# The order of the weight chunks in the expert stage of a transformer layer

### What does this kernel compute?

```
def expert_step(acc, inp):
    wg, wu, wd, cw = inp
    hidden = jax.nn.silu(t @ wg) * (t @ wu)
    return acc + cw[:, None].astype(t.dtype) * (hidden @ wd), None
out, _ = lax.scan(expert_step, jnp.zeros_like(t), (w_gate, w_up, w_down, combine.T))
```

### Which lines change?

Gate chunk 2 of the next tile moves from behind the four down chunks to ahead of them. The position in the list decides which engine makes the low part (every fourth is GpSimd's), so GpSimd now makes down chunk 8 where it made 9. VectorE makes the low part of the gated values ahead of the chunk at position 9 instead of 10. The release of the down weights' buffer and of the tile's result (`DOWN_DONE`) follows the last down chunk and so comes one position later.

```diff
-ORDER = ([(c, 0) for c in range(4, 8)] + [(0, 1), (1, 1)] + [(c, 0) for c in range(8, 12)]
-         + [(2, 1), (3, 1)])
+ORDER = ([(c, 0) for c in range(4, 8)] + [(0, 1), (1, 1), (2, 1)] + [(c, 0) for c in range(8, 12)]
+         + [(3, 1)])
...
-                    if p == 10:
+                    if p == 9:
                         hidden_lo(j)
                     lo_chunk(i, s, p, *order[p])
```

### Where does the old version spend its time?

One profiled execution on the slowest core, in us unless ns is written; L12 is line 12 of the kernel. 1 busy time (PEld: TensorE's weight loads), 2 busy tenths in 40 slices (PEclk: granted clock), 3 DMA queues, 4 the chain that ended last, 5 costly groups with the idle time before them and its releaser, 6 DMA issues.

```text
span 1526.2 us, 18838 instructions
## 1 busy us (share of the span) xinstructions
PE 1296.0 (85%) x6336; PEld 1042.2 (68%) x6336; DVE 975.1 (64%) x1237; ACT 709.1 (46%) x936; POOL 645.8 (42%) x462
## 2 busy tenths in 40 slices
PE   3799899997999686685999369999999999999990
PEld 3689788885777586674455347777777777777770
DVE  4588321114444767684111539999999999999973
ACT  5401312113544434423111147777777777777762
POOL 6300000006310426441332226677777777777753
PEclk9799999998999787886999669999999999999995
DMA  9756111104110000004111279989777636354526
GB/s 303 210 177 209 28 43 55 41 27 139 28 29 0 1 1 1 0 0 154 69 65 60 83 273 384 373 275 355 261 223 223 191 96 179 102 172 111 164 41 248
DMA packets 106268, 205.88 MB, mean 135 GB/s; under 512 B 4713, under 2 KB 48841, under 8 KB 106225
## 3 DMA queue, kind: packets, MB, share of 16 engines
q1 hardware_dynamic: 96066, 169.51, 31.4%
q0 software_dynamic: 9488, 33.20, 9.4%
q10 hardware_dynamic: 672, 2.62, 0.5%
HBM read 172.24 MB, written 29.93 MB: 132 GB/s over the span
## 4 chain that ended last, share of the span: by engine, by line
PE 62%; DVE 18%; DMA 8%; issue 8%; ACT 3%; POOL 1%; SPq 0%; DVEq 0%; ACTq 0%; POOLq 0%
PE PS L856 7%; DVE w_lo L1672 5%; PE PS L899 5%; PE PS L897 5%; PE PS L898 5%; PE PS L672 4%; PE PS L673 4%; PE PS L674 4%; DMA wg<-in_expert_w_gate 4%; PE PS L918 4%; PE PS L702 3%; PE PS L913 3%; PE PS L914 3%; PE PS L726 3%; DVE ada_sum L1265 2%
## 5 line engine op out<-in xcount | busy, mean ns | idle before, releaser
L897 PE MATMUL PS<-w_hi,XT_hi 128*128 128x512 f32 x496 | 201.2, 406 | 6.9 <-DVE w_lo L1672 5.4
L899 PE MATMUL PS<-w_hi,XT_lo 128*128 128x512 f32 x496 | 195.6, 394 | 0.0
L898 PE MATMUL PS<-w_lo,XT_hi 128*128 128x512 f32 x496 | 195.2, 393 | 0.0
L1672 DVE TENSOR_TENSOR w_lo<-wg,w_hi 128x1024 fp32r<-128x1024 f32 x93 | 187.5, 2044 | 9.9 <-ACT w_hi L1188 7.8
L1188 ACT ACTIVATE w_hi<-wu 128x1024 fp32r<-128x1024 f32 x124 | 131.5, 1062 | 78.1 <-PE PS L918 69.6
L1992 POOL TENSOR_TENSOR w_lo<-wu,w_hi 128x1024 fp32r<-128x1024 f32 x31 | 104.2, 3363 | 115.2 <-ACT w_hi L1188 115.2
L1672 DVE TENSOR_TENSOR w_lo<-wd,w_hi 128x1024 fp32r<-128x1024 f32 x93 | 149.6, 1635 | 1.5 <-ACT w_hi L1188 1.5
L1188 ACT ACTIVATE w_hi<-wg 128x1024 fp32r<-128x1024 f32 x124 | 124.5, 1058 | 24.1 <-DMA wg<-in_expert_w_gate 21.4
L1188 ACT ACTIVATE w_hi<-wd 128x1024 fp32r<-128x1024 f32 x124 | 123.9, 1062 | 0.6
L1833 POOL MEMSET head_ms<- 128x32 f32 x1 | 0.1, 124 | 288.0 <-DVE PT L1320 288.0
L765 PE MATMUL PS<-gk,ke 128*128 128x128 f32 x672 | 90.1, 301 | 29.9 <-ACT ke L1112 22.7
(11 more groups left out here) (335 smaller groups left out, 2770.4 us busy)
## 6 DMA issues: line engine op xcount, KB each, us to landing
wg<-in_expert_w_gate SPq DMA_DIRECT2D x16, 2048.0 KB, 12.7
wu<-in_expert_w_up SPq DMA_DIRECT2D x16, 2048.0 KB, 13.2
wd<-in_expert_w_down SPq DMA_DIRECT2D x16, 2048.0 KB, 10.6
ada<-in_w_ada SPq DMA_DIRECT2D x16, 1024.0 KB, 5.3
w_t<-in_w_in SPq DMA_DIRECT2D x17, 512.0 KB, 3.7
ada_first<-in_w_ada SPq DMA_DIRECT2D x8, 1024.0 KB, 10.2
X<-in_x SPq DMA_DIRECT2D x1, 4096.0 KB, 12.9
acc_rows<-X SPq DMA_DIRECT2D x8, 512.0 KB, 2.6
```

The costliest lines, as they stand in the source:

```text
L897: mm(o, XT_hi[s][:, k, :], hi, start=(k == 0), stop=False)
L898: mm(o, XT_hi[s][:, k, :], lo, start=False, stop=False)
L899: m = mm(o, XT_lo[s][:, k, :], hi, start=False, stop=(k == K - 1))
L1672: return V.tensor_tensor(dst, src, hi.bitcast(F32), ALU.subtract)
```

### How fast was the old version?

| what | value |
|---|---|
| time, median of 3 runs | 1531.33 us (1522.31 to 1532.57) |
| span of the profiled execution | 1526.2 us |
| PE (TensorE) busy | 1296.0 us, 85% |
| DVE (VectorE) busy | 975.1 us, 64% |
| ACT (ScalarE) busy | 709.1 us, 46% |
| POOL (GpSimd) busy | 645.8 us, 42% |
| down matmuls with the low part of the gated values (L918), first and last | 920.4 and 1488.9 us |

### What was expected?

It took TensorE, nearly always at work, and VectorE close behind as bounding the expert stage. Removing TensorE's wait, limited by VectorE's spare time, gave 18 to 24 us less: 1531 - 19 = 1512 us, with 8 chances in 10 for 1500 to 1530.

### What happened to the run time?

The edit cost 3.4% of the run time.

The changed kernel took 1578.81 us, median of 6 runs (1573.76 to 1583.55), against 1529.75 us for the kernel before in the same series (1521.83 to 1532.57). The ratio is 1.0336, 95% interval 1.0307 to 1.0365: slower by 49 us, where 19 us less had been forecast.

A forecast was written before the change was run, and what follows sets the result against it.

The forecast's parts named there:

- TensorE's wait for the low part of the gated values: At the first down chunk: 12.3 us in sixteen tiles, 0.77 us a tile, expected to vanish.
- a full 18 to 24 us: Expert stage, 31 tiles: 24 us if TensorE's whole wait goes, 18 us if VectorE's spare time limits it.
- VectorE's own waits: Expert stage: 4.7 and 4.5 us in sixteen tiles, 0.58 us a tile, the limit if its order costs as before.
- the moved low part: Expert stage: it changes where VectorE and GpSimd collide, which can free or cost some time; no size given.
- VectorE's work per tile would stay the same: Expert stage: the change adds no work; VectorE's order might cost it as much as before.
- the later release of the down result: Copy released one chunk later, but VectorE has three next-tile chunks to make first; counted as nothing.
- The way to a slower kernel: GpSimd's next-tile up piece between VectorE's chunks: 2.4 us less 0.58 a tile, about 1585 us; over 1% slower: 0.09.

### Why was the prediction wrong?

The main cause of the loss: with TensorE's old stop at the first down chunk gone, GpSimd's piece of the next tile's last up chunk became ready inside VectorE's run of three up chunks instead of at the start of the third. In every second tile it stretched that run from 3.5 to 5.7 us and brought a second collision that stretched the next tile's gate chunks from 3.5 to 5.9 us. The gated values then came late, and TensorE waited for them in 16 tiles, 56.1 us in sum (0.8 us before). When GpSimd was made to start that piece only behind VectorE's third up chunk, the changed kernel went from 1578.8 to 1546.3 us. When GpSimd's pieces were cut to 64 of 1024 columns, the rest being left out, the changed kernel took 1503.4 us and the old order with the same cut 1503.1 us.

- That TensorE's wait for the low part of the gated values would vanish was right: 12.3 us in sixteen tiles before, none after.
- That a full 18 to 24 us would come of it was wrong, and this is the step that failed. It took a wait out of TensorE's time, held against it only VectorE's own waits (0.58 us a tile), and counted nothing for the collisions of VectorE and GpSimd, of which it said that the moved low part "can free some time or cost some". But the wait also held back the release of the ring places by which ScalarE, and behind it GpSimd, start their next pieces. With the wait gone, GpSimd's piece came 1.74 us after the start of VectorE's run of up chunks instead of 2.32 us. The moved low part was not needed for it: the new order alone took 1584.1 us, and the sooner low part alone, in the old order, 1573.7 us, against 1530.3 us. Each removes the same wait.
- That VectorE's work per tile would stay the same was right: 271.2 us busy over 15 tiles (88.20, 92.81 and 90.17 us in three windows of 100 us) is 18.1 us a tile, and 96.39, 96.41 and 96.66 us over 16 tiles before is 18.1 us as well. But a collision of the same length costs nothing in one place and delays the gated values in another. Adding up VectorE's busy time doesn't see that.
- That nothing had to be counted for the later release of the down result held. VectorE waited up to 0.6 us for it in tiles in which it had caught up, and ahead of the gated values it still waited 0.3 us for TensorE.
- The way to a slower kernel was named rightly, GpSimd's up piece falling between VectorE's chunks, at 1585 us (by its own terms, 1.8 us in 31 tiles, 1587 us). Its chance, 0.09 for all that is slower by over 1%, was mis-sized. The trace of before had the margin: GpSimd's piece started at 1211.54 us, and two of VectorE's chunks of 1.16 us from 1209.22 end at 1211.54. GpSimd had missed an earlier turn by next to nothing, while the change was to bring it up to 0.77 us forward.
- The mechanism of that slower kernel was only roughly right, too, and that its 1585 us lies near the measured 1578.8 us is in part luck. The loss is not 1.8 us in every tile. One tile loses over 3.6 us of TensorE's time, in the next VectorE has mostly caught up, and then it begins again. The sum by the two traces: 55.3 us more of waiting for the gated values, 25 us less of the old wait, and the granted clock at 0.96 instead of 1.00 over the 580 us from 960 us on, worth about 23 us. That is 53 us, beside 51.4 us between the spans.

The collisions bear out the Trainium skill, SBUF — State Buffer, section "SBUF: two separate sides": a VectorE operation with two SBUF inputs and a GpSimd operation that reads SBUF exclude one another, and "the other fully blocks". Here the third up chunk, 2.2 us late, shows it. Two operations of VectorE that read one input from PSUM, the copy of the result (1212.69 us before) and the gated values (1205.19 us after), kept their 1.27 and 0.69 us beside a piece of GpSimd's.

### What carries over to other kernels?

When two engines exclude one another and their turns are set by when each becomes ready, taking a wait out of a third engine shifts those turns. Before the wait is counted as gain, take from the timeline how near each piece starts to a boundary of the other engine's pieces, and what lies behind a late one on the critical path. A chunk of the slower engine belongs beside work of the other that doesn't contend (here the reads from PSUM), and a semaphore can hold it there; here that alone gave back 33 us and left the kernel 16 us slower than before, and the rest would need the other pieces placed as well, which wasn't tried.

### What did the runs show of the hardware?

Where GpSimd waited for VectorE, it got its turn at the end of VectorE's running instruction, also when VectorE had more of the same in its queue: in the changed kernel GpSimd's piece, ready at 1214.99, ran between VectorE's second and third up chunk. The one that was ready at 1211.54 in the kernel before came as the third one began and took 3.43 us instead of 2.4 us.

Where VectorE waited for GpSimd, it did not always get the next turn. In the kernel in which GpSimd's piece of the last up chunk was held behind VectorE's up chunks (start us, us, engine, line, operation):

```profile
1190.23 1.60 POOL L1979 DMA_INDIRECT acc_rows<-Y,row_out  x1 [0.17 <-issue]
1191.30 2.98 POOL L1994 TENSOR_TENSOR w_lo<-wd,w_hi 128x1024 fp32r<-128x1024 f32 x1
...
1190.74 4.63 DVE L1672 TENSOR_TENSOR w_lo<-wd,w_hi 128x1024 fp32r<-128x1024 f32 x1
```

VectorE's chunk is on record 0.56 us sooner than GpSimd's piece, and yet it ended 1.1 us behind that piece, with 3.4 us of standing still. GpSimd was then going from one instruction to the next without a break. The gate chunk of the kernel before that took 3.88 us, from 1205.41 us, is a like case: GpSimd's piece, on record from 1205.80 us, took its 2.40 us all the same. What decides between the two there, no run tells.

TensorE's clock made the stalls dearer than their length. Two stretches of the changed kernel, each behind a wait of 3.65 us for the gated values. The columns are the window, its length, then PE, PEld, DVE, ACT and POOL busy us, the granted clock, DMA share and GB/s:

```profile
1186.00:1188.00 2.00, 0.97 (x7) 0.89 (x8) 2.00 (x3) 0.28 (x1) 1.26 (x1) 1.00 0.00 0
1188.00:1190.00 2.00, 2.00 (x7) 1.64 (x6) 1.75 (x3) 1.76 (x3) 0.00 (x0) 0.62 0.78 262
1190.00:1192.00 2.00, 2.00 (x6) 1.54 (x6) 1.31 (x2) 0.56 (x1) 1.36 (x1) 0.53 0.00 0
1192.00:1194.00 2.00, 2.00 (x11) 1.65 (x10) 0.85 (x1) 1.64 (x2) 1.56 (x1) 1.00 0.00 0
```

```profile
1224.00:1228.00 4.00, 0.35 (x3) 0.07 (x2) 4.00 (x4) 0.00 (x0) 3.84 (x3) 1.00 0.57 107
1228.00:1232.00 4.00, 4.00 (x20) 3.40 (x21) 3.75 (x4) 3.12 (x4) 0.96 (x2) 1.00 0.36 131
```

In the first the wait ends at 1187.03 us, and from 1188.45 us on the clock is at the lower of its two levels (1.2 instead of 2.4 GHz) for 3.4 us, with matmuls every 0.43 us instead of 0.23. In the second, behind a wait just as long, it stays at 1.00. That is the exception: the other seven waits from 1100 to 1400 us were followed by the lower level. In the kernel with GpSimd held back the clock fell behind a wait of 2.0 us as well (to 0.83 and 0.61 in the windows from 1199 and 1202 us). Why it stayed up the once, no run here tells. The Trainium skill, TensorE: Matmul & The Clock Gate, section "What's actually happening", says that the clock follows TensorE's recent activity. The first stretch agrees, the second doesn't show it, and the kernels with short GpSimd pieces, in which TensorE is busy without a gap from 1100 to 1400 us, hold 1.00 there.

Over the stage the clock reads as follows, in the kernel before, the changed kernel, and the changed kernel with GpSimd held back:

```profile
960.00:1480.00 520.00, 497.03 (x2316) 404.57 (x2315) 499.01 (x441) 389.04 (x441) 364.83 (x191) 1.00 0.62 198
```

```profile
960.00:1540.00 580.00, 526.53 (x2369) 429.83 (x2368) 519.25 (x447) 394.79 (x446) 345.48 (x195) 0.96 0.58 181
```

```profile
960.00:1500.00 540.00, 512.46 (x2314) 414.08 (x2313) 515.84 (x441) 388.41 (x440) 356.78 (x191) 0.97 0.62 194
```

At 0.97 the clock costs the last kernel about 16 us over 540 us, and TensorE's waits sum to only 2 us more than in the kernel before (29 against 27 us). That makes 18 of the 23 us between the two profiled executions (1549.2 and 1526.2 us); the medians differ by 16 us (1546.3 and 1530.3 us). It is a sum over its trace; the clock was not changed by itself.
